# Long convolution on one core: the inverse transform in sums over half the positions, outputs as their sums and differences

## The chip, the cores and the metric

The kernel runs on one core of a Trainium2 chip. The metric is the device time of one launch in microseconds (us), as the median of several runs. A core has five engines that run their own instruction streams and meet only at semaphores: TensorE (PE, matrix products, with its weight loads listed as PEld), VectorE (DVE), ScalarE (ACT), GpSimd (POOL) and SyncE (SP, which here only starts transfers). Products are summed in PSUM, a small memory of 8 banks that PE writes and DVE and ACT read; everything else lies in SBUF, 128 partitions wide.

## The reference, cut to what matters

One layer of a backbone over 256 tokens (L) and 2048 channels: a normalised input, one wide projection, two token mixers side by side (an SSD scan and a Hyena long convolution), a gated merge, and a mixture of experts. The change lies in the Hyena mixer alone:

```python
def fft_long_conv(u, kf, bias):
    L = u.shape[1]
    uf = jnp.fft.rfft(u, n=2 * L, axis=1)
    y = jnp.fft.irfft(uf * kf[None], n=2 * L, axis=1)[:, :L]
    return y + u * bias.astype(F32)
...
    v, x1, x2 = jnp.split(u3, 3, axis=-1)
    z2 = x1 * fft_long_conv(v, kf[:, 0], lp['hy_bias'][0])
    y_hy = (x2 * fft_long_conv(z2, kf[:, 1], lp['hy_bias'][1])).astype(dtype)
```

Every channel is convolved twice, each time with a filter as long as the sequence, and each result is multiplied by a second stream of the projection.

## The kernel before

The Fourier transforms are matrix products with constant tables. A block of 512 channels goes through the two convolutions in turn, so there are 4 blocks and 8 convolutions, numbered n = 0 to 7 (n even: the first of a block, n odd: the second). One convolution is a chain of steps over several engines: the filter is made (`filters` on PE, `decayed` on DVE, `absolute` on ACT, `absolute_sum` on POOL, `norms` on PE, `taps` on DVE) and transformed (`spectrum` on PE, `keep_spectrum` on ACT); the signal is folded about its middle (`fold_v` or `fold_z` on POOL), turned (`turn` on PE, `keep_turned` on ACT) and transformed (`forward` on PE); the two spectra are multiplied (`product` on DVE); the product is transformed back (`inverse` on PE, L1668) and multiplied by the second stream (`scaled` on DVE, L1982).

The inverse takes a spectrum of four parts in tile `hs` (even and odd cosine, even and odd sine, 128 frequencies each, 512 channels). For each of 4 channel tiles, four matrix products of 256 columns add up in half a PSUM bank (banks 4 and 5), one per part, with the table `idft` (128 frequencies, 4 parts, 256 positions) as the moving operand. A product in plain fp32 stands in the trace as two passes (two MATMUL records and two weight loads). So one inverse is 4 x 4 products, 32 passes.

Beside this chain PE streams the projection that makes the three streams: 31 "lanes" of `project(b)`, each four weight slabs of 512 KB. A slab is loaded by SP, split into a high part by ACT (`split_hi`, L183) and a low part by DVE (`split_lo`, L187), and multiplied by PE (L1605 and L1607; in the last 7 lanes L193 to L195). After a lane, ACT copies the result out (`copy_out`, L1763) and DVE runs the short convolution on it (`conv`, L1886 to L1912), or in the last lanes a gate product (`merge`, L1921).

The order of the work is written out by hand, as one list per engine. Within the round of block i the lanes are numbered pp = 0 to 5 (6 in the last). The parts that matter here:

- PE: after lane 1, `inverse(first)` and at once `filters(second)`; after lane 4, `inverse(second)`, and in all rounds but the last also `filters` and `turn` of the next block's first convolution. `filters` makes four pieces m = 0 to 3 in banks 6 and 7; piece 2 goes into the bank of piece 0, so it waits until DVE has read that (semaphore `hmul`).
- DVE: in lane 2, the four splits, the short convolution of lane 1, then `scaled(first)` and `decayed(second)`; in lane 5, the four splits, `scaled(second)`, then `decayed` of the next block (not in the last round), `lows` and the short convolution. `decayed` reads the filter pieces out of banks 6 and 7 into `hs` (L1930) and so raises `hmul`.
- ACT: in lane 2, three splits, the copy of lane 1, the fourth split, then `absolute`; in lane 5 the same, then `highs` (L1795).

`scaled(n, x)` waits for the inverse and then runs four products of 128 x 256, each reading PSUM, a scale per channel, and the stream `x`.

```python
for c in range(4):
    for f in range(4):
        mm = pe.matmul(k.psum[4 + c // 2][:, (c % 2) * L:(c % 2 + 1) * L],
                       hs[:, f, c * P:(c + 1) * P], idft[:, f, :], start=(f == 0), stop=(f == 3))
```

Of the kernel before, what the change touches and what calls it, by code (L numbers as in the profile page):

```python
# [16 lines left out]
ACT = mybir.ActivationFunctionType  # L17
ALU = mybir.AluOpType
# [3 lines left out]
P = 128  # L22
D = 2048
L = 256
# [38 lines left out]
def shape_constants():  # L63

    p, f = np.meshgrid(np.arange(P), np.arange(P), indexing="ij")
    tri = np.stack([p == f, p <= f, p >= f, p > f, p < f, p >= 0]).astype(np.float32)
    t = np.linspace(0.0, 1.0, L, dtype=np.float32)
    w = (2 * math.pi * np.arange(L, dtype=np.float32)[:, None] / L).astype(np.float32)
    bands = np.linspace(1e-4, (EMB - 1) // 2 - 1, (EMB - 1) // 2, dtype=np.float32)[None, :]
    feats = np.concatenate([t[:, None], np.cos(bands * w), -np.sin(bands * w)], axis=-1)  # L70
    slow, fast = math.log(1e-2) / 1.5, math.log(1e-2) / 0.3
    deltas = np.abs(np.linspace(slow, fast, D, dtype=np.float32))
    decay = np.exp(-t[:, None] * deltas[None, :]).astype(np.float32)
    j = np.arange(P)
    order = [j, j + 1, L - 1 - j, np.where(j == 0, L - 1, L - j)]
    dec = np.stack([decay[o] for o in order], axis=1)
    dec[0, 3] = 0.0
    feats = np.concatenate([feats[order[n]] for n in (0, 2, 1, 3)])
    th = 2 * np.pi / (2 * L)
    even, odd = th * (2.0 * j + 2), th * (2.0 * j + 1)  # L80
    even_re, even_im = even.copy(), even.copy()
    even_re[P - 1], even_im[P - 1] = 0.0, np.pi
    n = j[:, None] + 0.0
    at = L / 2 - 0.5 - n
    fwd = np.stack([np.cos(even_re * at), np.cos(odd * at), np.sin(even_im * at), np.sin(odd * at)], axis=1)
    spec = np.stack([np.cos(even_re * (n + 0.5)), np.cos(odd * (n + 0.5)), -np.sin(even_im * (n + 0.5)),
                     -np.sin(odd * (n + 0.5))], axis=1)
    out = np.arange(L) - (L / 2 - 1.0)
    inv = np.stack([np.cos(even_re[:, None] * out), np.cos(odd[:, None] * out), -np.sin(even_im[:, None] * out),
                    -np.sin(odd[:, None] * out)], axis=1) * (2.0 / (2 * L))  # L90
    inv[P - 1, 0] = 1.0 / (2 * L)
    inv[P - 1, 2] = -np.cos(np.pi * out) / (2 * L)
    as32 = lambda a: np.ascontiguousarray(a, dtype=np.float32)
    return {"tri": as32(tri.transpose(1, 0, 2)), "feats": as32(feats.T), "decay": as32(dec),
            "fwd": as32(fwd), "spec": as32(spec), "idft": as32(inv),
            "slots": as32(np.tile(np.arange(P), (P, 1)))}
# [101 lines left out]
def build(nc, io, consts):  # L198
    ctx = ExitStack()
    with ctx:  # L200
        k = Box()
# [3 lines left out]
        def place(name, shape, dt=F32, at=None):  # L205

            size = -(-4 * int(np.prod(shape[1:])) // 32) * 32
            where = addr[0] if at is None else at
            t = nc.alloc_sbuf_tensor_at(name, list(shape), dt, offset=where)
            assert where + size <= end, (name, where + size - end)  # L210
            if at is None:
                addr[0] += size
            k.where[name] = (where, where + size)
            return t

        def after(name):
            return k.where[name][1]
# [4 lines left out]
        def sems(phase, *names):  # L222
            return [sem(f"{phase}_{n}") for n in names]
# [11 lines left out]
        for part, name in enumerate(("h_hi", "h_lo")):  # L235
            start = k.where["h"][0] + part * 4 * 2 * KT * L
# [59 lines left out]
        full = place("p1_full", [P, 4, 512], at=k.where["p1_toks"][0])  # L296
# [8 lines left out]
        s = Box()  # L305
# [407 lines left out]
        s = Box()  # L713
# [407 lines left out]
        s = Box()  # L1121
# [300 lines left out]
        def branch_src(i, n):  # L1422
# [9 lines left out]

        hyo_src = gate_out_src(1, wview(io["w_hy_out"][0]))

        fwd = place("p6_fwd", [P, 4, P], at=ch)
        spec = place("p6_spec", [P, 4, P], at=after("p6_fwd"))
        idft = place("p6_idft", [P, 4, L], at=after("p6_spec"))
        decay = place("p6_decay", [P, 4, 512], at=after("p6_idft"))
        assert after("p6_decay") <= ch + 4 * KT * L
        brow = place("p6_brow", [1, 512], at=k.where["tri"][0] + 4 * P)  # L1440
# [6 lines left out]
        tok = place("p6_tok", [P, 2, 512], at=after("p6_fold"))  # L1447
        hs = place("p6_hs", [P, 4, 512], at=after("p6_tok"))
        ktab = place("p6_ktab", [P, 4, 512], at=after("p6_hs"))
        s = Box()  # L1450
        (s.zeroed, s.tables, s.w3, s.decay, s.padded, s.summed, s.conved, s.folded, s.turned,
         s.tcopied, s.hgen, s.hmul, s.nabs, s.nadd, s.nsum, s.bfly, s.kmm, s.kcopy, s.umm, s.prod, s.vmm,
         s.z2, s.full, s.hi, s.merged, s.pool) = sems(
            "p6", "zeroed", "tables", "w3", "decay", "padded", "summed", "conved", "folded",
            "turned", "tcopied", "hgen", "hmul", "nabs", "nadd", "nsum", "bfly", "kmm", "kcopy", "umm", "prod",
            "vmm", "z2", "full", "hi", "merged", "pool")
        w3_d = io["hy_f_w3"][0].rearrange("f (o b n) -> f o b n", o=2, b=2)
        LEAD = (CONV - HY_SHORT) // 2
        NB = 31
# [4 lines left out]
        with nc.Block() as block:  # L1464
# [63 lines left out]
            def _(pe):  # L1528
# [135 lines left out]
                def inverse(n):  # L1664
                    pe.wait_ge(s.prod, n + 1)
                    for c in range(4):
                        for f in range(4):
                            mm = pe.matmul(k.psum[4 + c // 2][:, (c % 2) * L:(c % 2 + 1) * L],  # L1668
                                           hs[:, f, c * P:(c + 1) * P], idft[:, f, :], start=(f == 0), stop=(f == 3))
                    mm.then_inc(s.vmm, 1)  # L1670

                for i in range(5):
                    first, second = 2 * i - 2, 2 * i - 1
# [23 lines left out]
            def _(act):  # L1697
# [78 lines left out]
                def absolute(n):  # L1776
                    act.wait_ge(s.hmul, 4 * n + 4)
                    act.activation(ktab[:], hs[:], ACT.Abs).then_inc(s.nabs, 1)
# [6 lines left out]
                def keep_turned(n):  # L1785
# [4 lines left out]
                        ins = act.activation(tok[:, part, :], k.psum[4 + part][:], ACT.Copy)  # L1790
                    ins.then_inc(s.tcopied, 1)

                def highs(i):
                    act.wait_ge(s.full, i + 1)
                    act.activation(k.ys_hi[:, 4 * i:4 * i + 4, :], x2[:], ACT.Copy).then_inc(s.hi, 1)  # L1795

                for i in range(5):
                    first, second = 2 * i - 2, 2 * i - 1
                    for pp in range(lanes(i)):
                        b = 6 * i + pp  # L1800
                        for q in range(3):
                            st.split_hi(act, 0, 192, HY0 + 4 * b + q)
                        if b:
                            copy_out(b - 1)
                        else:
                            keep(7)
                        st.split_hi(act, 0, 192, HY0 + 4 * b + 3)
                        if i and pp == 1:
                            keep_spectrum(first)
                        if i and pp == 2:  # L1810
                            absolute(second)
                        if i and pp == 3:
                            keep_turned(second)
                        if i and pp == 4:
                            keep_spectrum(second)
                        if i and pp == 5:
                            highs(i - 1)
                        if i < 4 and pp == 5:
                            absolute(2 * i)
                            keep_turned(2 * i)  # L1820
# [3 lines left out]
            def _(dve):  # L1824
                own = k.own
# [97 lines left out]
                def decayed(n):  # L1923
                    if n % 2 == 0:
                        dve.wait_ge(s.decay, 16 * (n // 2) + 16)
                    if n:
                        dve.wait_ge(s.vmm, n)
                    for m in range(4):
                        dve.wait_ge(s.hgen, 4 * n + m + 1)
                        dve.tensor_tensor(hs[:, m, :], k.psum[6 + m % 2][:], decay[:, m, :],  # L1930
                                          ALU.mult).then_inc(s.hmul, 1)

                def inv_norm(n, c):
                    at = 40 + 4 * (n % 2) + c
                    return k.small[:, at:at + 1]
# [41 lines left out]

                def scaled(n, x):

                    dve.wait_ge(s.vmm, n + 1)  # L1980
                    for c in range(4):
                        ins = dve.scalar_tensor_tensor(out=x[:, c, :], in0=k.psum[4 + c // 2][:, (c % 2) * L:(c % 2 + 1) * L],  # L1982
                                                       scalar=inv_norm(n, c), in1=x[:, c, :], op0=ALU.mult, op1=ALU.mult)
                    return ins

                def lows(i):
# [4 lines left out]
                for i in range(5):  # L1991
                    first, second = 2 * i - 2, 2 * i - 1
                    for pp in range(lanes(i)):
                        b = 6 * i + pp
# [89 lines left out]
        s = Box()  # L2084
# [986 lines left out]
```

## Time and profile before

| what | us |
|---|---|
| median of 3 runs | 2307.1 (2306.82 to 2307.68) |
| span of the profiled execution, first to last instruction | 2297.7 |
| what lies around the span (median less span) | 9.4 |
| PE busy in the span | 2163.7 (94%) |
| DVE busy | 1571.9 (68%) |
| ACT busy | 1036.8 (45%) |
| POOL busy | 114.1 (5%) |

The profile is of one execution, whose own total time is not listed; its span is. A matrix product's record begins when it enters the array, and its end is modelled, so neighbouring records overlap; the pace is read from the starts. "PEclk" is the granted clock of TensorE as a share of full speed: 1.00 is 2.4 GHz, 0.50 is 1.2 GHz.

### The profile page before, as it was taken

The numbers are of one execution on the slowest core, as the hardware profiler recorded it, in microseconds if no ns is written. First come the engines' busy times: TensorE is split into PE (matmuls) and PEld (weight loads), VectorE is DVE, ScalarE is ACT, GpSimd is POOL, SyncE is SP. The second block draws the span as 40 slices with busy tenths as digits, with TensorE's granted clock in tenths as the row PEclk, the third lists the DMA queues.
The fourth block names the chain that finished last, engine by engine and source line by source line (L and its number), as shares of the span: only waits on it lengthen the run. The fifth ranks groups of instructions, "written<-read, shape, count | busy, mean of one in ns | idle before, by whom it ended". The sixth has DMA issues, their size and how long they took to land. (4 is left out here: it accounts for less than half of the span.)

```text
span 2297.7 us, 30762 instructions
## 1 busy us (share of the span) xinstructions
PE 2163.7 (94%) x11866; PEld 1747.0 (76%) x11866; DVE 1571.9 (68%) x2162; ACT 1036.8 (45%) x1353; POOL 114.1 (5%) x133
## 2 busy tenths in 40 slices
PE   5999998999999999999999999996899999999997
PEld 2478885546899777777778999985688888778775
DVE  3357878775654677877775445554677777899997
ACT  4243233123554433333333334443655555677775
POOL 1000000000000011111210100000000000000000
PEclk9999999999999999999999999997999999999998
DMA  9954566897576634343434556743478888899995
GB/s 320 357 188 144 186 189 230 288 341 235 183 230 180 182 115 133 115 133 115 133 115 124 167 167 184 242 133 119 145 259 288 278 279 264 309 359 387 363 339 199
DMA packets 314372, 500.78 MB, mean 218 GB/s; under 512 B 16941, under 2 KB 160904, under 8 KB 313078
## 3 DMA queue, kind: packets, MB, share of 16 engines
q1 hardware_dynamic: 309254, 481.02, 63.1%
q0 software_dynamic: 4976, 17.83, 2.4%
q8 instruction: 94, 1.54, 0.3%
q14 instruction: 48, 0.39, 0.0%
HBM read 496.65 MB, written 2.13 MB: 217 GB/s over the span
## 5 line engine op out<-in xcount | busy, mean ns | idle before, releaser
L187 DVE TENSOR_TENSOR w_lo<-raw,w_hi 128x1024 fp32r<-128x1024 f32 x680 | 824.5, 1238 | 398.1 <-ACT w_hi L183 386.4
L183 ACT ACTIVATE w_hi<-raw 128x1024 fp32r<-128x1024 f32 x680 | 709.0, 1058 | 637.0 <-PE bank L195 465.2
L193 PE MATMUL bank<-h,w_hi 128*128 128x256 f32 (+1 forms) x896 | 294.8, 329 | 10.7 <-DVE w_lo L187 4.3
L195 PE MATMUL bank<-h,w_lo 128*128 128x256 f32 (+1 forms) x896 | 290.2, 324 | 0.0
L194 PE MATMUL bank<-h,w_hi 128*128 128x256 f32 (+1 forms) x896 | 290.0, 324 | 0.0
L1605 PE MATMUL bank<-h,w_hi 128*128 128x512 f32 x768 | 276.4, 404 | 0.0
L1607 PE MATMUL bank<-h,w_lo 128*128 128x256 f32 x768 | 216.1, 281 | 0.0
L193 PEld LDWEIGHTS bank<-h,w_hi 128*128 128x128 f32 x896 | 172.8, 193 | 37.8 <-issue 16.5
L195 PEld LDWEIGHTS bank<-h,w_lo 128*128 128x128 f32 x896 | 172.4, 192 | 13.2
L194 PEld LDWEIGHTS bank<-h,w_hi 128*128 128x128 f32 x896 | 172.9, 193 | 12.5 <-issue 0.5
L1605 PEld LDWEIGHTS bank<-h,w_hi 128*128 128x128 f32 x768 | 145.5, 189 | 38.0 <-issue 3.7
L1607 PEld LDWEIGHTS bank<-h,w_lo 128*128 128x128 f32 x768 | 146.3, 190 | 1.4 <-issue 1.4
L193 PE MATMUL bank<-ys_hi,w_hi 128*128 128x256 f32 x512 | 145.0, 283 | 0.0
L195 PE MATMUL bank<-ys_hi,w_lo 128*128 128x256 f32 x512 | 144.9, 283 | 0.0
L194 PE MATMUL bank<-ys_lo,w_hi 128*128 128x256 f32 x512 | 144.9, 283 | 0.0
L193 PE MATMUL bank<-w_hi,ys_hi 128*128 128x512 f32 x256 | 103.2, 403 | 18.5 <-DVE w_lo L187 18.4
L193 PE MATMUL bank<-w_hi,mt_hi 128*128 128x512 f32 x256 | 102.1, 399 | 4.8 <-DVE w_lo L187 4.8
L193 PE MATMUL bank<-w_hi,hidt_hi 128*128 128x512 f32 x256 | 101.4, 396 | 5.5 <-DVE hidt_lo L2881 3.8
L193 PE MATMUL bank<-w_hi,h 128*128 128x512 f32 x256 | 101.4, 396 | 4.1 <-DVE w_lo L187 4.1
L195 PE MATMUL bank<-w_hi,ys_lo 128*128 128x512 f32 x256 | 101.1, 395 | 0.0
L194 PE MATMUL bank<-w_lo,ys_hi 128*128 128x512 f32 x256 | 100.9, 394 | 0.0
L194 PE MATMUL bank<-w_lo,h 128*128 128x512 f32 x256 | 100.4, 392 | 0.0
(446 smaller groups left out, 3697.1 us busy)
## 6 DMA issues: line engine op xcount, KB each, us to landing
raw<-in_w_in SPq DMA_DIRECT2D x240, 512.0 KB, 4.2
raw<-in_ada_w SPq DMA_DIRECT2D x192, 512.0 KB, 6.1
raw<-in_moe_w_gate SPq DMA_DIRECT2D x128, 512.0 KB, 5.1
raw<-in_moe_w_up SPq DMA_DIRECT2D x128, 512.0 KB, 5.5
raw<-in_moe_w_down SPq DMA_DIRECT2D x128, 512.0 KB, 6.0
raw<-in_w_ssd_out SPq DMA_DIRECT2D x32, 512.0 KB, 4.2
raw<-in_w_hy_out SPq DMA_DIRECT2D x32, 512.0 KB, 3.4
raw<-in_w_o SPq DMA_DIRECT2D x32, 512.0 KB, 4.3
```

Source lines behind the costliest of these rows:

```text
L183: act.activation(self.k.w_hi[:, j % HL, :], self.k.raw[:, j % RAW, :], ACT.Copy).then_inc(self.hi_ready, 1)
L187: dve.tensor_tensor(self.k.w_lo[:, j % HL, :], self.k.raw[:, j % RAW, :], self.k.w_hi[:, j % HL, :].bitcast(F32), ALU.subtract).then_inc(s ...
L193: pe.matmul(out, lhs[0], rhs[0], start=start, stop=False)
L194: pe.matmul(out, lhs[0], rhs[1], start=False, stop=False)
L195: return pe.matmul(out, lhs[1], rhs[0], start=False, stop=stop)
L1605: mm = pe.matmul(bank[:], st.hi(j, 4)[:, kk, cols], h_both[:, :, 0, kt, :], start=(kt == 0), stop=False)
L1607: mm = pe.matmul(bank[:, 0:L], st.lo(j, 4)[:, kk, cols], k.h_hi[:, 0, kt, :], start=False, stop=(kt == KT - 1))
```

## The change

The positions of the output lie symmetrically about the middle of the sequence. A cosine has the same value at +m and -m, a sine the opposite one. The changed inverse makes the cosine sums for positions 0 to 128 (129 columns) and the sine sums for 128 positions, side by side in the same half bank; one further block of columns carries the Nyquist frequency's even part. So the part products have 256 (even sine with the Nyquist columns), 128, 129 and 129 columns in place of four times 256. The table `idft` shrinks from 1024 to 642 columns.

ACT gets a new step, `antis_out(n)`: after the inverse it copies the sine sums of two channel tiles out of each bank (128 x 256) and, with a tiny operation (128 x 4), the two positions that need no partner. `scaled` waits for that step in place of the inverse; it first forms the upper half of the positions by addition and the lower half by subtraction (reading the cosine sums in PSUM, for the lower half backwards), two of each, 128 x 254, into a new tile `whole`, and then multiplies as before, from SBUF. `whole` and `antis` lie where `hs` lies, so `decayed` waits for the end of `scaled` (`z2` or `full`) in place of the inverse.

```diff
+    sym, anti = np.arange(P + 1.0), np.concatenate([[float(P)], np.arange(1.0, P)])
...
+    inv = np.concatenate([nyquist, even_sin, odd_sin, even_cos, odd_cos], axis=1) * (2.0 / (2 * L))
...
                 def inverse(n):
                     pe.wait_ge(s.prod, n + 1)
                     for c in range(4):
-                        for f in range(4):
-                            mm = pe.matmul(k.psum[4 + c // 2][:, (c % 2) * L:(c % 2 + 1) * L],
-                                           hs[:, f, c * P:(c + 1) * P], idft[:, f, :], start=(f == 0), stop=(f == 3))
+                        for f, out, width, at in ((2, 0, 2 * P, 0), (3, P, P, 2 * P), (0, 0, P + 1, 3 * P),
+                                                  (1, 0, P + 1, 4 * P + 1)):
+                            first = (c % 2) * L + out
+                            mm = pe.matmul(k.psum[4 + c // 2][:, first:first + width], hs[:, f, c * P:(c + 1) * P],
+                                           idft[:, at:at + width], start=(f == 2), stop=(f == 1))
                     mm.then_inc(s.vmm, 1)
...
+                def antis_out(n):
+
+                    act.wait_ge(s.vmm, n + 1)
+                    for b in range(2):
+                        two = k.psum[4 + b][:].rearrange("p (c n) -> p c n", c=2)
+                        act.activation(antis[:, 2 * b:2 * b + 2, :], two[:, :, P:2 * P], ACT.Copy)
+                        ins = act.activation(whole[:, 2 * b:2 * b + 2, P - 1::P], two[:, :, 0::P], ACT.Copy)
+                    ins.then_inc(s.antis, 1)
...
                         if i and pp == 2:
+                            antis_out(first)
                             absolute(second)
...
                         if i and pp == 5:
+                            antis_out(second)
                             highs(i - 1)
...
                 def decayed(n):
                     if n % 2 == 0:
                         dve.wait_ge(s.decay, 16 * (n // 2) + 16)
-                    if n:
-                        dve.wait_ge(s.vmm, n)
+                    if n % 2:
+                        dve.wait_ge(s.z2, n // 2 + 1)
+                    elif n:
+                        dve.wait_ge(s.full, n // 2)
...
                 def scaled(n, x):
 
-                    dve.wait_ge(s.vmm, n + 1)
+                    dve.wait_ge(s.antis, n + 1)
+                    for b in range(2):
+                        two = k.psum[4 + b][:].rearrange("p (c n) -> p c n", c=2)
+                        at = slice(2 * b, 2 * b + 2)
+                        own.inc(dve.tensor_tensor(whole[:, at, P:2 * P - 1], two[:, :, 1:P], antis[:, at, 1:P], ALU.add))
+                        own.inc(dve.tensor_tensor(whole[:, at, 0:P - 1], two[:, :, P - 1:0:-1], antis[:, at, P - 1:0:-1],
+                                                  ALU.subtract))
                     for c in range(4):
-                        ins = dve.scalar_tensor_tensor(out=x[:, c, :], in0=k.psum[4 + c // 2][:, (c % 2) * L:(c % 2 + 1) * L],
-                                                       scalar=inv_norm(n, c), in1=x[:, c, :], op0=ALU.mult, op1=ALU.mult)
+                        dve.wait_ge(own.sem, own.at(2 if c < 2 else 0))
+                        ins = dve.scalar_tensor_tensor(out=x[:, c, :], in0=whole[:, c, :], scalar=inv_norm(n, c),
+                                                       in1=x[:, c, :], op0=ALU.mult, op1=ALU.mult)
                     return ins
```

## Rows read from the trace of the kernel before

**Rows 1.** The page: the span.

```profile
span 2297.7 us, 30762 instructions
```

**Rows 2.** Stretch of the lanes: length, busy us by engine (count), PEclk, DMA share, GB/s.

```profile
735.00:1277.00 542.00, 520.01 (x2838) 415.77 (x2836) 389.25 (x541) 192.21 (x245) 71.18 (x56) 0.99 0.43 130
```

**Rows 3.** Timeline round an inverse after lane 1: start, us, engine, line [idle before, releaser].

```profile
849.12 7.07 PE L1668 MATMUL bank<-p_idft,p_hs 128*128 128x256 f32 x32
856.12 1.13 PE L1628 MATMUL bank<-p_w,hmid 64*128 64x512 f32 x4
858.54 1.72 PE L1628 MATMUL bank<-p_w,hmid 64*128 64x512 f32 x4 [1.29 <-DVE p_hs L1930]
...
853.53 1.67 DVE L1912 SCALAR_TENSOR_TENSOR p_v<-p_pad,vcol,p_v 128x256 f32<-128x256 f32 x4
856.23 1.66 DVE L1982 SCALAR_TENSOR_TENSOR p_x<-bank,small,p_x 128x256 f32<-128x256 f32 x4 [1.03 <-PE bank L1668]
857.81 1.28 DVE L1930 TENSOR_TENSOR p_hs<-bank,p_decay 128x512 f32<-128x512 f32 x2
```

**Rows 4.** Timeline round an inverse after lane 4, same block, and one DVE row of the last round.

```profile
907.05 7.07 PE L1668 MATMUL bank<-p_idft,p_hs 128*128 128x256 f32 x32
916.47 1.72 PE L1628 MATMUL bank<-p_w,hmid 64*128 64x512 f32 x4 [1.29 <-DVE p_hs L1930]
...
914.16 1.66 DVE L1982 SCALAR_TENSOR_TENSOR p_x<-bank,small,p_x 128x256 f32<-128x256 f32 x4 [4.05 <-PE bank L1668]
...
1196.43 1.66 DVE L1982 SCALAR_TENSOR_TENSOR p_x<-bank,small,p_x 128x256 f32<-128x256 f32 x4 [3.27 <-PE bank L1668]
```

**Rows 5.** Waits of PE, 730 to 1300 us: us in total, times, longest.

```profile
PE bank L1628 <- DVE p_hs L1930: 11.5, 8, 2.5
```

**Rows 6.** Timeline of fp32 products of 128 columns, the first and the last of eight.

```profile
391.93 0.38 PE L1192 MATMUL bank<-tri,p_spans 128*128 128x128 f32 x2
...
393.49 0.39 PE L1193 MATMUL bank<-tri,p_spans 128*128 128x128 f32 x2
```

**Rows 7.** Groups by line, 730 to 1300 us: shapes, count | busy, mean ns | idle before.

```profile
L1886 DVE TENSOR_TENSOR p_pad<-p_pad,bank 128x256 f32<-128x256 f32 x48 | 17.9, 415 | 0.1
L1912 DVE SCALAR_TENSOR_TENSOR p_v<-p_pad,vcol,p_v 128x256 f32<-128x256 f32 x32 | 13.3, 480 | 0.0
L1982 DVE SCALAR_TENSOR_TENSOR p_x<-bank,small,p_x 128x256 f32<-128x256 f32 x32 | 13.3, 477 | 22.4 <-PE bank L1668 22.4
```

**Rows 8.** Timeline: a pair of additions from PSUM, and a pair of copies by ACT.

```profile
852.10 0.75 DVE L1886 TENSOR_TENSOR p_pad<-p_pad,bank 128x256 f32<-128x256 f32 x2
...
849.32 0.66 ACT L1763 ACTIVATE p_pad<-bank 128x256 f32<-128x256 f32 x2 [1.65 <-PE bank L1607]
```

**Rows 9.** Timeline of PE behind the last inverse.

```profile
1253.45 0.47 PE L193 MATMUL bank<-h,w_hi 128*128 128x256 f32 x1
```

**Rows 10.** Timeline of PE: three longer gaps outside the stalls.

```profile
543.11 0.79 PE L193 MATMUL bank<-w_hi,h 128*128 128x512 f32 x1 [4.09 <-DVE w_lo L187]
...
1281.16 0.58 PE L193 MATMUL bank<-h,w_hi 128*128 128x256 f32 x1 [4.33 <-DVE w_lo L187]
...
2268.15 0.50 PE L193 MATMUL bank<-w_hi,hidt_hi 128*128 128x512 f32 x1 [3.03 <-DVE hidt_lo L2881]
```

**Rows 11.** Stretches behind gaps: length, PE busy (count), PEclk, DMA share, GB/s.

```profile
799.60:806.10 6.50, 6.50 (x19) 0.50 0.31 85
860.80:864.10 3.30, 3.30 (x12) 0.50 0.00 0
918.90:923.00 4.10, 4.10 (x26) 1.00 0.00 0
543.10:546.70 3.60, 3.59 (x9) 0.50 0.68 202
1281.20:1284.00 2.80, 2.80 (x13) 0.50 0.58 135
2268.10:2272.00 3.90, 3.85 (x17) 1.00 0.12 48
```

More of the change, by code:

```diff
@@ L87, in shape_constants @@
                      -np.sin(odd * (n + 0.5))], axis=1)
[L88 to L92, printed above, removed]
+    sym, anti = np.arange(P + 1.0), np.concatenate([[float(P)], np.arange(1.0, P)])
+    even_cos, odd_cos = np.cos(even_re[:, None] * sym), np.cos(odd[:, None] * sym)
+    even_sin, odd_sin = -np.sin(even_im[:, None] * anti), -np.sin(odd[:, None] * anti)
+    even_cos[P - 1], even_sin[P - 1] = 0.5, 0.0
+    nyquist = np.zeros((P, P))
+    nyquist[P - 1], even_sin[P - 1, 0] = -0.5 * np.cos(np.pi * sym[:P]), -0.5 * np.cos(np.pi * P)
+    inv = np.concatenate([nyquist, even_sin, odd_sin, even_cos, odd_cos], axis=1) * (2.0 / (2 * L))
     as32 = lambda a: np.ascontiguousarray(a, dtype=np.float32)
@@ L1433, in build @@
         hyo_src = gate_out_src(1, wview(io["w_hy_out"][0]))
+        IDFT = 3 * P + 2 * (P + 1)
         fwd = place("p6_fwd", [P, 4, P], at=ch)
         spec = place("p6_spec", [P, 4, P], at=after("p6_fwd"))
-        idft = place("p6_idft", [P, 4, L], at=after("p6_spec"))
+        idft = place("p6_idft", [P, IDFT], at=after("p6_spec"))
         decay = place("p6_decay", [P, 4, 512], at=after("p6_idft"))
@@ L1449, in build @@
         ktab = place("p6_ktab", [P, 4, 512], at=after("p6_hs"))
+        whole = place("p6_whole", [P, 4, L], at=k.where["p6_hs"][0])
+        antis = place("p6_antis", [P, 4, P], at=after("p6_whole"))
+        assert after("p6_antis") <= after("p6_hs")
         s = Box()
@@ L1452, in build @@
          s.tcopied, s.hgen, s.hmul, s.nabs, s.nadd, s.nsum, s.bfly, s.kmm, s.kcopy, s.umm, s.prod, s.vmm,
-         s.z2, s.full, s.hi, s.merged, s.pool) = sems(
+         s.z2, s.full, s.hi, s.merged, s.pool, s.antis) = sems(
             "p6", "zeroed", "tables", "w3", "decay", "padded", "summed", "conved", "folded",
             "turned", "tcopied", "hgen", "hmul", "nabs", "nadd", "nsum", "bfly", "kmm", "kcopy", "umm", "prod",
-            "vmm", "z2", "full", "hi", "merged", "pool")
+            "vmm", "z2", "full", "hi", "merged", "pool", "antis")
         w3_d = io["hy_f_w3"][0].rearrange("f (o b n) -> f o b n", o=2, b=2)
```

## The prediction

> **What bounds the kernel now.** I read the span first [rows 1]: 2297.7 us. The runs' median is 2307.1, so 9.4 us lie around the span; the change touches nothing there, and I add them unchanged. Then I looked at the stretch that holds all eight inverses, by engine: from 735 to 1277 us PE is busy 520 of 542 us at a mean granted clock of 0.99, DVE 389, ACT 192, and the transfers take less than half of what they could [rows 2]. So PE sets the pace of this stage, and whatever PE loses or gains in it moves the end. The next question is what PE does in the 22 us in which it is not busy. Half of them have one cause: the filter products wait for `decayed` on DVE, 8 times, 11.5 us in all, 2.5 us at the longest [rows 5]. Eight is the number of convolutions. The longest belongs to the first filter, which follows no inverse; the other seven waits stand right behind seven of the eight inverses and take 1.29 us each, 9.0 together, with which the sum closes. Only the eighth inverse has no filter behind it.
>
> The timeline shows how such a stall is built. After lane 1 the inverse runs from 849.12 for 7.0 us, the first two filter pieces follow at 856.12, and the third waits until 858.54 for DVE [rows 3]. DVE meanwhile ends its short convolution 1.03 us before the inverse is done, scales from 856.23 and starts `decayed` at 857.81. After lane 4 the picture is the same, except that DVE has nothing before the scaling and waits 4.05 us for the inverse; in the last round, where a gate product replaces the convolution, it waits 3.27 us even after lane 1 [rows 4]. So behind seven inverses the path that sets PE's restart is: inverse, scaling, `decayed`, third filter piece. The change shortens the first link and lengthens the second.
>
> **PE: the inverse.** 32 passes of 256 columns take 7.0 us, 0.219 us a pass [rows 3]. Passes of 128 columns in plain fp32 stand at 391.93 and, seven pairs later, at 393.49: 14 passes in 1.56 us, 0.111 each [rows 6]. A channel tile now needs twice 256 + 128 + 129 + 129 columns: 2 x (0.219 + 0.111 + 0.112 + 0.112) = 1.11 us, four tiles 4.43. Each inverse is 2.57 us shorter, 20.6 us over eight. Bounds: the pace of [rows 6] could be missed if the short passes were held by their weight loads (a rival below); it can't be beaten by much, as 0.111 is half of 0.219.
>
> **ACT: the new copies.** Per inverse two copies of 128 x 256 from PSUM and two of 128 x 4. A pair of copies of 128 x 256 takes 0.66 us [rows 8]. The tiny ones lie between nothing and another pair, so the step takes 0.66 to 1.32; I take 0.9, nearer the lower end as they hold a sixty-fourth of the elements. Add 0.04 for the second hop between engines, the time DVE takes today from the inverse's end (856.19) to its start [rows 3]. ACT has done its last split before and only waited at this place, for `absolute` or `highs`; nothing else queued behind the new wait is needed earlier than today.
>
> **DVE: additions, subtractions, scaling.** Two additions of 128 x 256 with a PSUM operand take 0.75 us, one of them 0.415 [rows 7, 8], so the second starts 0.335 after the first. Four come to 1.34 us. Two of the four read PSUM backwards, and no DVE row shows that: bounds are 0.335 each (as fast as forwards) and 0.67 (double), and I take the first, the nearest row in shape. The four scalings now read SBUF: the same form takes 480 ns from SBUF and 477 from PSUM [rows 7], so their 1.66 us stay. The Trainium skill (VectorE: DVE Perf Modes, section on the TRN2 errata) gives VectorE a fixed cost of 58 cycles per operation from SBUF and 120 from PSUM; as an estimate from that page the scalings would gain 0.26 us per inverse, 1.8 us over seven, and the sum below would be 2315. The rows show no such difference, so it is left out. `decayed` must now wait for the scaling to be finished, where today it starts 0.08 us before that (857.81 against 857.89) [rows 3]: +0.08. The smaller table, loaded once long before, costs and gains nothing.
>
> **The restart after seven inverses.** Where DVE was waiting for the inverse (after lane 4 in three rounds, after lane 1 in the last: four cases), `decayed` moves by -2.57 + 0.94 + 1.34 + 0.08 = -0.21 us. Where it came from the short convolution (three cases) the sine copies are there at 854.56, the convolution ends at 855.20, and DVE starts 1.03 us earlier than today: -1.03 + 1.34 + 0.08 = +0.39. PE restarts with it: 4 x -0.21 + 3 x 0.39 = +0.3 us. The eighth inverse gives its 2.57 in full, as the next lane follows it at once [rows 9]. In plain times the change is worth -2.2 us: nearly the whole 20.6 is turned into a longer wait of PE. That wait grows from 1.29 by 2.57 less 0.21 to 3.65 us in four cases, and by 2.57 plus 0.39 to 4.25 in three.
>
> **The clock.** A longer wait is not only idle time. After the wait of 2.5 us before the first filter's third piece, PE worked at 1.2 GHz for 6.5 us; after one of the seven waits of 1.29 us it did so for 3.3 us (from 860.8), after the next, and the others, it stayed at 2.4 GHz [rows 5, 11]. Outside the stalls, gaps of 4.09 and 4.33 us were followed by 1.2 GHz for 3.6 and 2.8 us of work, and one of 3.03 us was not [rows 10, 11]. So at 1.29 us it is one in seven, and above 2.4 us three gaps of four. New waits of 3.65 and 4.25 us, with thin filter pieces before and after them, belong with the gaps that fell: I expect all seven to. The Trainium skill (TensorE: Matmul & The Clock Gate, section on HAM oscillation) describes a kernel whose matmul bursts are separated by waits and restart at half clock every time. By that rule all seven fall too, and the sum is the one below; the gap of 3.03 us does not follow it.
>
> The price of one fall is half of the work done in it: 2.8, 3.3, 3.6 and 6.5 us of work at half speed cost 1.4, 1.65, 1.8 and 3.25 [rows 11]. The ends are 1.4 and 3.25; I take their mean, 2.0. Seven cost 14.0, less the 1.65 that today's fall costs already: +12.4.
>
> **Sum.** 2307.1 - 2.2 + 12.4 = 2317 us. With 1.4 a fall it is 2313, with 3.25 it is 2326.
>
> **Rivals.**
> 1. *The clock holds*, as it does today in six of seven stalls. For it: the gap of 3.03 us. Against it: the waits become longer than that one. The time is then 2307.1 - 2.2 = 2305, and with two or three falls up to 2311: no change that can be told. Chance 0.17.
> 2. *The shorter inverse comes through, faster.* It would need the sums and copies to be hidden on DVE and ACT, so that the restart follows the inverse. DVE's idle time before the scaling decides: 1.03 us in three cases, more than 2.57 in the other five [rows 3, 4], so at most 3 x 1.03 + 5 x 2.57 = 16 us, 2291. Against it: the new operations stand between inverse and scaling, not beside it. Chance 0.04.
> 3. *DVE is slower on the backward reads.* At 0.67 us for two of the four operations, 0.67 us more per stall, 4.7 in all: 2322, and with the dearer falls 2331. Chance 0.05.
> 4. *The change does not make the inverse shorter*: a short pass, held by its weight load, takes as long as one of 256 columns. The pace in [rows 6] speaks against it. The restart then comes 0.94 + 1.34 + 0.08 = 2.36 us later in four cases and 2.32 in three (the copies end at 857.13), 16.4 in all, and with the falls the time is 2336. Chance 0.03.
>
> **How the numbers follow.** The forecast has the remaining 0.71. The likeliest case gives 2317; its own bounds are 2313 to 2326. The range 2307 to 2327 takes in the part of rival 1 with some falls and half of rival 3; what it leaves out (rival 2, rival 4, the clock holding everywhere) is about 2 in 10. A measurement of this kernel can tell about 0.2%, 4.6 us, from no change. Slower by more than that: forecast, rivals 3 and 4, 0.79. Within it: rival 1, 0.17. Faster: rival 2, 0.04.
>
> **What would show it.** In the changed profile the inverse's passes should sum to 4.4 us per call; the seven waits of the filter products for DVE should be 3.5 to 4.5 us each, some 28 us in place of 9; PEclk should show 0.50 behind most of them, and the stage should last about 10 us longer. DVE should start `decayed` within half a microsecond of where it does today, counted from the end of the lane. If the waits are that long and the clock stays at 1.00, rival 1 is right; if the waits stay at 1.3, my chain over DVE is wrong, and the change gains.

## The result and the profile after

The change makes the kernel slower by a few tenths of a per cent. Two sets of runs were timed beside runs of the kernel before:

| set | before, median us (runs) | after, median us (runs) | ratio, 95% interval |
|---|---|---|---|
| first | 2306.87 (20) | 2311.38 (20) | 1.0028 (1.0017 to 1.0039) |
| second, the run `after_timed` below | 2303.54 (17) | 2311.35 (12) | 1.0041 (1.0026 to 1.0055) |

The forecast was 2317 us against 2307.1, a ratio of 1.0043. The second interval holds it, the first ends just below it; the time lies in the stated range. The first set's difference, 4.5 us, is as small as what the prediction called the least that can be told (4.6 us); what the two intervals show is that the sign is right, and the traces have to show the mechanism.

The page of the profile gives the span:

```profile
span 2310.1 us, 30826 instructions
```

PE's waits from 730 to 1310 us, the row of the filter products (us in total, times, longest):

```profile
PE bank L1634 <- DVE p_hs L1951: 29.3, 8, 4.1
```

The line numbers have moved: the filter products are L1634, `decayed` is L1951. The one wait that was 11.5 us [rows 5] is now 29.3. Its eight parts are the 2.49 of the first filter, as before, and 3 x 4.13 and 4 x 3.6 behind the inverses. So of 20 us that PE saves in its inverses (8 x 2.50, see below), 17.8 come back in one line.

The timeline round the inverse after lane 1 (start, us, engine, line, operation):

```profile
848.89 4.57 PE L1676 MATMUL bank<-p_idft,p_hs 128*128 128x256 f32 x32
853.39 1.13 PE L1634 MATMUL bank<-p_w,hmid 64*128 64x512 f32 x4
853.50 0.38 ACT L1806 ACTIVATE p_antis<-bank 128x256 f32<-128x256 f32 x1 [2.80 <-PE bank L1676]
853.78 0.17 ACT L1807 ACTIVATE p_whole<-bank 128x4 f32<-128x4 f32 x1
853.83 0.39 ACT L1806 ACTIVATE p_antis<-bank 128x256 f32<-128x256 f32 x1
854.09 0.20 ACT L1807 ACTIVATE p_whole<-bank 128x4 f32<-128x4 f32 x1
854.88 0.41 DVE L2005 TENSOR_TENSOR p_whole<-bank,p_antis 128x254 f32<-128x254 f32 x1
855.22 0.41 DVE L2006 TENSOR_TENSOR p_whole<-bank,p_antis 128x254 f32<-128x254 f32 x1
...
856.21 1.66 DVE L2010 SCALAR_TENSOR_TENSOR p_x<-p_whole,small,p_x 128x256 f32<-128x256 f32 x4
857.90 1.29 DVE L1951 TENSOR_TENSOR p_hs<-bank,p_decay 128x512 f32<-128x512 f32 x2
858.65 2.67 PE L1634 MATMUL bank<-p_w,hmid 64*128 64x512 f32 x4 [4.13 <-DVE p_hs L1951]
```

This answers to [rows 3]. The inverse takes 4.50 us from its start to the next product, where it took 7.00. But the third filter piece follows the inverse's start by 9.76 us (848.89 to 858.65), where it was 9.42 (849.12 to 858.54): the restart is 0.34 us later. DVE comes from its short convolution at 854.88, 0.59 us after the sine copies (854.29), and adds 1.33 us of sums before the scaling.

The same after lane 4, which answers to [rows 4]:

```profile
907.74 4.57 PE L1676 MATMUL bank<-p_idft,p_hs 128*128 128x256 f32 x32
...
913.17 0.42 DVE L2005 TENSOR_TENSOR p_whole<-bank,p_antis 128x254 f32<-128x254 f32 x1 [2.37 <-ACT p_whole L1807]
...
917.00 1.94 PE L1634 MATMUL bank<-p_w,hmid 64*128 64x512 f32 x4 [3.63 <-DVE p_hs L1951]
```

Here DVE waits for ACT's last copy, and PE restarts 9.26 us after the inverse's start, 0.16 sooner than before (9.42). Both ways the restart hardly moves.

What follows the restart is told by the clock. Stretches of the kernel after behind four of the seven waits (length, PE busy and count, PEclk, DMA share, GB/s):

```profile
858.60:863.60 5.00, 4.95 (x11) 0.50 0.01 3
918.30:921.60 3.30, 3.30 (x12) 0.51 0.00 0
...
975.20:979.70 4.50, 4.42 (x9) 0.50 0.00 0
...
1208.50:1215.20 6.70, 6.70 (x26) 0.50 0.00 0
```

The other three read the same (1034.4, 1091.2 and 1150.4 us). Behind all seven waits PE works at 1.2 GHz, where it did so behind one [rows 11].

The stretch that the change touches runs from the end of the first filter's second piece to the end of the last lane. In the first profile of the kernel before (length, PE busy and count, PEclk, DMA share, GB/s):

```profile
797.10:1276.80 479.70, 457.88 (x2477) 0.99 0.41 123
```

In the profile of the kernel after:

```profile
796.60:1286.40 489.80, 450.15 (x2478) 0.95 0.40 120
```

Two more profiles of each were taken by the runs below. The second of the kernel before:

```profile
800.50:1280.20 479.70, 457.83 (x2476) 0.99 0.40 123
```

The second of the kernel after:

```profile
798.70:1290.10 491.40, 451.72 (x2476) 0.95 0.39 120
```

The third ones give 479.7 and 491.2 us. So it is 479.7 us three times against 489.8, 491.4 and 491.2: 10.1 to 11.7 us more. PE's busy time falls by 6 to 8 us, and the stretch is longer all the same.

### The profile page after: what moved, and what is told of

Its sections match the earlier page's. It is cut to its first block and busy times, and to the rows that moved or that the text cites. A ratio compares the mean times of both kernels' runs of the same rounds, so it can differ in the third digit from the quotient of the medians.

```text
span 2310.1 us, 30826 instructions
## 1 busy us (share of the span) xinstructions
PE 2158.5 (93%) x11866; PEld 1743.4 (75%) x11866; DVE 1580.0 (68%) x2194; ACT 1042.8 (45%) x1385; POOL 113.4 (5%) x133
## 5 line engine op out<-in xcount | busy, mean ns | idle before, releaser
L196 PEld LDWEIGHTS bank<-h,w_hi 128*128 128x128 f32 x896 | 174.5, 195 | 12.7 <-issue 0.5
L196 PE MATMUL bank<-w_lo,hidt_hi 128*128 128x512 f32 x256 | 100.8, 394 | 0.0
```

The lines of the kernel that those rows point to most:

```text
L196: pe.matmul(out, lhs[0], rhs[1], start=False, stop=False)
```

## The experiments

**The kernel before, unchanged** (`before_again`, and later `before_third`), to see whether the one fall of the clock in the first profile was typical.

> The kernel before, unchanged, for a second profile of it. Theory: how many of the seven restarts run at 1.2 GHz differs from execution to execution of the kernel before, since its waits of 1.29 us lie at the edge; the first profile, with one fall and a span of 2297.7 us, was an execution with few. In this one the waits are again 1.29 us, the span is about 2300 plus 1.65 us for every fall beyond one, so 3 to 6 falls at about 2305 to 2308. Rival: the number of falls is always one, and the spread of the times of the kernel before comes from other stages; then one fall again, whatever the span.

> The kernel before, unchanged, for a third profile. Theory: the same stretch takes 480 us, with one fall behind the seven stalls, for the third time. Rival: other falls, and a stretch of 478 to 490 us.

Measured: 2306.55 us with a span of 2304.8, and 2304.87 with 2302.5. The stretch is 479.7 us in both, with one fall of the clock behind the same first stall, at 864.3 and 862.0 us. In `before_again`, ahead of that fall, in it and behind it:

```profile
810.00:864.00 54.00, 51.47 (x251) 1.00 0.40 122
864.30:867.60 3.30, 3.30 (x13) 0.50 0.00 0
868.00:1280.20 412.20, 395.29 (x2193) 1.00 0.40 124
```

So my theory for the first of these runs falls, and the rival holds: the three profiled executions of the kernel before do not differ in the seven stalls. They differ elsewhere: the span less the stretch is 1818.0, 1825.1 and 1822.8 us in the three profiles before, and 1820.3, 1821.7 and 1818.3 in the three after. So the rest of the program varies by some 7 us between executions, and three profiles a side show no difference there.

**The short inverse without the copies and sums** (`nosums`; the output's sums and differences are not formed).

```diff
-                    dve.wait_ge(s.antis, n + 1)
+                    dve.wait_ge(s.vmm, n + 1)
...
-                        ins = dve.scalar_tensor_tensor(out=x[:, c, :], in0=whole[:, c, :], scalar=inv_norm(n, c),
+                        ins = dve.scalar_tensor_tensor(out=x[:, c, :], in0=k.psum[4 + c // 2][:, (c % 2) * L:(c % 2 + 1) * L],
```

> The short inverse alone: the copies by ScalarE and the additions and subtractions are left out, and the scaling reads PSUM behind the inverse as before (so the sums and differences of the output are not formed). Theory: the added steps are what gives the gain back; without them decayed moves 2.57 us forward in four cases and 1.03 in three, the waits are 1.29 in the four and about 2.8 in the three, and the eighth inverse gives 2.57. That is 16 us less than the kernel before in plain times, some 3 to 5 more or less with the falls of the clock: 2288 to 2296 us, a ratio of 0.993 to 0.998. Rival (the wait is set by something else on VectorE, not by the chain inverse, copies, sums, scaling): the waits stay near 4 us and the time near that of the changed kernel, a ratio of 1.00 or more.

Measured: 2296.03 us against 2306.09, ratio 0.9953 (0.9934 to 0.9972). The row of PE's waits:

```profile
PE bank L1634 <- DVE p_hs L1949: 16.7, 8, 2.8
```

The stretch, and one of the restarts after lane 4 with the work behind it:

```profile
794.20:1269.00 474.80, 447.76 (x2476) 0.96 0.40 124
...
911.35 2.11 PE L1634 MATMUL bank<-p_w,hmid 64*128 64x512 f32 x4 [1.47 <-DVE p_hs L1949]
...
912.70:916.00 3.30, 3.30 (x12) 0.51 0.00 0
```

The waits are 2.80 in the three cases behind a short convolution and 1.4 to 1.5 in the four others, 16.7 us in place of 29.3. So the added steps on ACT and DVE make 12.6 of the 17.8 us that came back; the other 5.2 stay without them, most of it (3 x 1.51) where DVE is still busy with the short convolution when the shorter inverse ends. The restarts come 1.0 us sooner than in the kernel before in the three cases and 2.3 in the four; with the eighth inverse that is about 15 us in plain times. The stretch is only 4.9 us shorter all the same: in this run's trace the clock fell behind six of the seven waits, the three of 2.80 us and the three of 1.47 to 1.48, and held behind the one of 1.42. The theory had allowed 3 to 5 us for the falls; they took about 10 by this difference. The medians differ by 10.1 us, so the time still came out at the edge of the stated 2288 to 2296.

**The waits filled with throw-away products** (`warm_before`: five behind each of the seven inverses; `warm_after`: fifteen). They write a bank that the next lane overwrites.

```diff
+                        if m == 2 and n:
+                            warm(b)
...
+                    for _ in range(15):
+                        pe.matmul(k.psum[2 * (b % 2)][:], st.hi(j, 4)[:, 0, 0:P], h_both[:, :, 0, 0, :],
+                                  start=True, stop=True)
```

> The kernel before, with five products of 512 columns on slabs that are split already, into a bank that the next lane overwrites, between the second and the third filter piece behind each of the seven inverses: about 1.15 us of work inside waits of 1.29 us, so that TensorE hardly stands idle. Theory (falls of the clock in most executions of the kernel before, cost about 1.65 us each): granted clock 1.00 behind all seven, time 2298 to 2301 us against 2307, a ratio of 0.996 to 0.998. Rival (one fall only): at most 1.7 us less, a ratio of 0.999 to 1.000.

> The changed kernel, with fifteen such products in the same place, about 3.45 us of work inside waits of 3.6 to 4.1 us. Theory: the granted clock stays at 1.00 behind all seven, the restart is no later than in the changed kernel, and 14 us of half speed go: 2296 to 2300 us, a ratio of 0.995 to 0.998 against the kernel before, and within 3 us of the kernel before with its own products added. Rival (the falls cost nothing because other work hides them): the time stays at 2311 us, a ratio of 1.002 or more.

Measured: `warm_before` 2300.43 us, ratio 0.9976 (0.9960 to 0.9993); `warm_after` 2299.95, ratio 0.9965 (0.9953 to 0.9978). The stretch of `warm_before`, and the part of it behind the fall at the first filter:

```profile
799.70:1277.70 478.00, 465.20 (x2513) 0.99 0.40 123
...
810.00:1277.70 467.70, 457.40 (x2487) 1.00 0.40 124
```

The same of `warm_after`, and the clock behind two of its restarts:

```profile
800.00:1276.30 476.30, 461.97 (x2581) 0.99 0.40 124
...
810.00:1276.30 466.30, 454.33 (x2558) 1.00 0.40 124
...
862.20:866.00 3.80, 3.80 (x17) 1.00 0.00 0
921.00:925.00 4.00, 4.00 (x24) 1.00 0.01 2
```

This pair takes the change apart. With no fall behind the seven stalls in either kernel, the changed one is 1.7 us shorter in the stretch (476.3 against 478.0): that is what the change is worth in plain times, from one profile of each. The products take 13.5 to 15.1 us from the changed kernel (489.8 to 491.4 in its three profiles, 476.3 here) and lie inside the waits: the third filter piece follows the inverse's start by 9.76 us (852.36 to 862.12), as it did without them, and the other six restarts differ from those of the changed kernel by no more than 0.01 us. So that is what the seven falls cost, about 2 us each. In `warm_before` the products take 1.7 us from the kernel before (479.7 to 478.0), one fall. So the rival was right for `warm_before`: one fall only. Its medians differ by 5.7 us; the stretch explains 1.7 of them, and the interval's upper end of 0.9993 is that much. The time lies in the theory's range too, but its reason, falls in most executions, does not hold.

**Own work in the wait** (`fill_before`, `fill_after`): the third and fourth filter piece go behind the first two slabs of the next lane, in all eight convolutions.

```diff
+                        if m == 2:
+                            project(b, range(2))
                         if m >= 2:
                             pe.wait_ge(s.hmul, 4 * n + m - 1)
```

> The kernel before, with the third and fourth filter piece moved behind the first two slabs of the next lane (all eight convolutions), so that TensorE has 5.6 us of its own work while VectorE scales and runs decayed. Theory: the eight waits (11.5 us) go, and with them the two falls of the clock in this stage (about 3.0 and 1.65 us): 16 us less, 2290 us, a ratio of 0.993. Rival (the filter chain is late instead: the norms then wait for GpSimd's sums): some 2 us per convolution come back as a wait of the norms, the time is 2300 or more, a ratio above 0.997.

> The changed kernel with the same move. Theory: the shorter inverse was worth its 20.6 us all along and was only turned into waiting; with the wait covered it shows in full: 29.3 us of waits and the falls behind eight stalls go, 2290 - 20 = 2270 us, a ratio of 0.984 against the kernel before and 20 us less than the kernel before with the same move. Rival (the copies and sums hold TensorE in another place, as a wait of turn or norms): no more than 5 us less than the kernel before with the same move, a ratio of 0.991 or more.

Measured: `fill_before` 2300.69 us, ratio 0.9985 (0.9966 to 1.0004); `fill_after` 2279.71 us, ratio 0.9897 (0.9871 to 0.9924). The waits of PE in `fill_after`, all that are over 1 us at once:

```profile
PE bank L1641 <- POOL p_ktab L1513: 7.8, 8, 1.4
...
PE bank L195 <- DVE w_lo L189: 5.3, 2, 4.3
...
PE bank L1652 <- DVE p_hs L1970: 2.6, 3, 1.2
```

Its stretch, from the same event as above:

```profile
800.70:1256.80 456.10, 434.09 (x2478) 0.99 0.42 129
```

In `fill_before` the same wait of PE, and the stretch:

```profile
PE bank L1635 <- POOL p_ktab L1507: 7.7, 8, 1.4
```

```profile
795.00:1273.60 478.60, 457.44 (x2476) 0.99 0.40 123
```

The filter products' wait for DVE is gone from both. For the kernel before the rival holds: the norms now wait for GpSimd's sums, 7.7 us, and with small waits beside it the stretch is 1.1 us shorter and no more. The clock has a part in that. The two falls of the kernel before are gone, but the trace has four others in this stretch, each 3.4 us, at 923.6, 981.7, 1039.7 and 1210.4 us; in `fill_after` there is one, of 6.8 us. The first of the four, and the one of `fill_after`:

```profile
923.60:927.00 3.40, 3.40 (x11) 0.50 0.71 205
...
1032.00:1038.80 6.80, 6.26 (x20) 0.51 0.77 239
```

The difference between the two filled kernels is the cleaner result. With the wait covered by PE's own work, the shorter inverse shows in full: the third filter piece follows the inverse's start by 13.90 us in `fill_before` and 11.40 in `fill_after`, 2.50 sooner, as much as one inverse saves, and eight save 20.0. The medians differ by 2300.69 - 2279.71 = 21.0 us and the stretches by 22.5, of which about 3.4 are the clock (an estimate: half of 13.6 us at half speed, less half of 6.8). So the theory's 20 us between the two held, while its 2270 us did not, because `fill_before` came out at 2300.69 and not at 2290. This version is 1.0% faster than the kernel before and 31.7 us faster than the change by itself.

**The norms moved too** (`fill2_after`): behind the first slab of the lane that follows, on top of `fill_after`.

```diff
...
+                        elif (i and pp == 3) or (i and pp == 0):
+                            project(6 * i + pp, range(1))
+                            norms(second if pp == 3 else first)
+                            project(6 * i + pp, range(1, 4))
...
-                            norms(second)
```

> The changed kernel with the two filter pieces moved as in the run before, and the norms moved behind the first slab of the lane that follows, so that TensorE no longer waits there for GpSimd's sums. Theory: the 7.8 us of waits of the norms go, the granted clock falls once less in this stage, and nothing new takes their place, since the steps behind the norms are not due before the end of that lane: 2270 to 2272 us against 2279.7, a ratio of 0.985 to 0.987. Rival (the spectrum then waits for VectorE, whose taps come later): the gain is under 3 us, 2277 us or more.

Measured: 2290.25 us, ratio 0.9938 (0.9919 to 0.9957), 10.5 us slower than `fill_after`; its stretch, 463.4 us, is 7.3 longer. PE's waits:

```profile
PE bank L1611 <- DVE w_lo L189: 10.3, 6, 3.6
PE bank L195 <- DVE w_lo L189: 7.9, 2, 4.3
```

The 7.8 us of waits for GpSimd are gone, as the theory had it, but longer waits for the low parts of the slabs have taken their place, 10.3 and 7.9 us where `fill_after` has 1.9 and 5.3, up to 3.56 us at once within the lanes. Neither theory named them; the rival's time came true, but not its reason. The trace shows DVE behind: after lane 4 the late filter pieces and the short convolution come ahead of its splits, and two operations of that convolution take 4.00 us in place of 0.74 while GpSimd sums. That pair is no dearer here than in `fill_after` (3.99) or in the kernel before (4.01), so it does not explain the difference by itself. That the wait of the norms had given DVE the time to catch up is the reading that fits; no run tests it.

**The kernel after, unchanged** (`after_again`, `after_timed`).

> The changed kernel, unchanged, for a second profile of it. Theory: from the end of the first filter's second piece to the end of the last lane it takes 490 us as in the first profile (480 in both profiles of the kernel before), with seven falls; what differs from execution to execution lies before and behind this stretch. Rival: the number of falls behind the stalls differs, and the stretch is several us shorter or longer.

> The changed kernel, unchanged, timed again. Theory: in the stretch that the change touches it is 10 us slower in every profile, and the smaller difference of the medians so far (4.5 us) is the draw of what differs between executions elsewhere; the ratio comes out between 1.002 and 1.0045. Rival: the stretch behind the last lane is shorter with the change, by the phase in which the clock's falls meet it, and the ratio stays at 1.002 to 1.003.

Measured: 2315.93 us in one run, and the ratio of 1.0041 in the table, which the theory's range holds. The stretches are above: 491.4 and 491.2, seven falls each time, a fall now and then longer than in the first profile. The rest of the span is no shorter than before beyond the spread (1818 to 1822 us against 1818 to 1825). Behind the last lane, where the rival looked, it is 1023.7, 1023.0 and 1023.9 us against 1020.9, 1024.6 and 1024.4 before, not shorter. That a small part of the rest differs systematically can't be excluded with three profiles a side.

## Why the prediction was right, and where a term was off

*What bounds the stage* was right: 17.8 of the 20 us went into the wait of the filter products for DVE, the one row that was read as the stage's main stall.

*The inverse* was forecast at 4.43 us and took 4.50, so the paces of [rows 3, 6] hold within 0.07 us an inverse.

*The copies* were forecast at 0.9 us and take 0.79 (853.50 to 854.29). *The sums* were forecast at 1.34 and take 1.33, and the backward reads cost nothing: 410 ns against 414 forwards. *The scaling* takes as long from SBUF as from PSUM:

```profile
L2010 DVE SCALAR_TENSOR_TENSOR p_x<-p_whole,small,p_x 128x256 f32<-128x256 f32 x32 | 13.3, 475 | 0.0
L2005 DVE TENSOR_TENSOR p_whole<-bank,p_antis 128x254 f32<-128x254 f32 x16 | 6.6, 414 | 10.9 <-ACT p_whole L1807 10.9
L2006 DVE TENSOR_TENSOR p_whole<-bank,p_antis 128x254 f32<-128x254 f32 x16 | 6.6, 410 | 0.0
```

475 ns against 477 [rows 7]. The Trainium skill (VectorE: DVE Perf Modes, section on the TRN2 errata) gives the two sources different fixed costs; for this operation the measurement does not show it.

*The restart* was forecast at +0.39 and -0.21 us, and moved by +0.34 and -0.16. The longer waits were forecast at 4.25 and 3.65 and are 4.13 and 3.6. The eighth inverse, forecast to give 2.57, gave 2.39 (from its start to the next lane's first product 6.71 us before, 4.32 after). In plain times the change was forecast to be worth 2.2 us; the two warmed kernels differ by 1.7.

*The clock* was the step on which the sign hung. All seven restarts fell to 1.2 GHz, as forecast, and their price is shown by `warm_after`: 13.5 to 15.1 us, against 14.0 forecast. (The 2.0 of one fall was the mean of the four prices; the mean of their two ends is 2.3, which would have made 2319.) The Trainium skill (TensorE: Matmul & The Clock Gate, section on HAM oscillation) describes matmul bursts that stand behind waits, there for DMA, and restart at half clock each time; here the trace agrees seven times of seven. The reason that the prediction gave, waits longer than those that had held, is not all of it: in `nosums` waits of 1.47 us fell too. Rival 1, the clock holding, is out by the trace. By the time alone it would not be, since it was put at up to 2311 us with three falls (2309 by its own prices, since the fall of today had to be taken off). Rival 2, the gain coming through, is out too, except where the wait is covered (`fill_after`).

*In the stretch* the forecast was +10.2 us and the profiles have +10.1, +11.7 and +11.5.

*The whole time* is where the forecast was off, 2311.4 us in place of 2317. It put the rest of the program at no change, and there the account stays open. The stretch is 10.1 to 11.7 us longer, but the medians differ by 4.5 us in the first set (interval 3.9 to 9.0) and by 7.8 in the second (6.0 to 12.7). So 2 to 7 us are missing, and the first set's interval does not hold the 10.1. The other kernels show the like: against the kernel before, the medians of `nosums`, the two warmed and the two filled kernels lie 2.4 to 5.2 us lower than their stretches say, that of `fill2_after` 3.0 higher. The profiles do not show where this comes from.

The first term of the prediction, "9.4 us lie around the span", was a misreading, but not the reason for the miss, since it was added back as it had been taken off. Where a run's own span is known, 1.8 to 2.9 us lie between it and the run's time (2311.89 and 2310.1, 2306.55 and 2304.8 in two of the profiled ones). So the first profiled execution took about 2299.5 us, which is among the times of its kernel, while 2307.1 was the median of three others.

## What to carry to other kernels

A shorter matrix product gains only as much as the restart behind it moves. Here the next product of its engine waits for a chain over other engines that starts when the shorter one ends, and the change lengthened that chain by about as much as it shortened the product. Read that chain before the product itself, and put other work of the same engine into the wait (here 31.7 us). The waits that grew from 1.29 to about 4 us were all followed by half speed, 13.5 to 15.1 us in all, so that a change that is nearly even in plain times came out slower. When a profile's span stands well away from the median of the runs, compare the length of the changed stretch between profiles as well as the whole times; where the two disagree, as here by 2 to 7 us, a part of the account is still open.

## What was not expected of the hardware

The fall of the clock in this stage repeats: in three executions of the kernel before, the same one of seven equal waits of 1.29 us, the first, was followed by 1.2 GHz. Why that one is not shown. And a wait need not be long: in `nosums` waits of 1.47 us, between filter products that use half the array's rows, were followed by 1.2 GHz three times of three, though the fourth of their kind, of 1.42 us, was not. One of 2.99 to 3.03 us late in the program was followed by it in some executions and in others not (1.2 GHz for 5.2 us from 2277.8 in the first profile after, 2.4 GHz in [rows 11]).
